# A decoder layer's first phase rebuilt as slots of one token tile

**Trace summary.** One profiled execution on the slowest core, in us unless ns is written; L12 is line 12 of the kernel. 1 busy time (PEld: TensorE's weight loads), 2 busy tenths in 40 slices (PEclk: granted clock), 3 DMA queues, 4 the chain that ended last, 5 costly groups with the idle time before them and its releaser, 6 DMA issues.

```text
span 1401.2 us, 20991 instructions; the slowest of 8 cores (1394.0 to 1401.2 us)
## 1 busy us (share of the span) xinstructions
PE 1247.0 (89%) x7944; PEld 699.3 (50%) x7944; DVE 633.1 (45%) x934; ACT 430.2 (31%) x716; POOL 80.5 (6%) x95
## 2 busy tenths in 40 slices
PE   1366999799999969999999888999999979999994
PEld 0242333444555636555555444555558854444783
DVE  0391566433056622299838596222226452122334
ACT  1371666300331336345820240111133032111003
POOL 1000000000020000011200000000000000000000
PEclk9957999855999989999999999999999999999997
DMA  8976000670057997510336622444244394543753
GB/s 185 217 151 104 1 1 3 134 117 1 1 100 175 223 214 161 127 31 13 50 95 117 139 58 38 74 77 69 31 65 62 46 206 88 80 60 46 87 65 121
DMA packets 116328, 127.12 MB, mean 91 GB/s; under 512 B 35782, under 2 KB 96838, under 8 KB 116199
## 3 DMA queue, kind: packets, MB, share of 16 engines
q0 software_dynamic: 70640, 67.64, 34.0%
q1 hardware_dynamic: 45591, 58.14, 14.0%
HBM read 171.20 MB, written 23.65 MB: 139 GB/s over the span
## 4 chain that ended last, share of the span: by engine, by line
PE 73%; DMA 9%; DVE 8%; issue 5%; ACT 3%; SPq 1%; DVEq 0%; POOL 0%; ACTq 0%; POOLq 0%
PE ps L344 21%; PE ps L627 11%; PE ps L621 11%; PE ps L651 9%; PE ps L439 4%; PE ps L455 4%; DMA ADA<-w_ada 3%; DMA qd<-Q 2%; PE ps L479 2%; PE ps L480 2%; PE ps L598 2%; ACT sqj L816 1%; PE ps L401 1%; DMA WS<-w_s 1%; PE ps L518 1%
## 5 line engine op out<-in xcount | busy, mean ns | idle before, releaser
L344 PE MATMUL ps<-hT,WH 128*128 128x512 bf16 (+1 forms) x1280 | 243.1, 349 | 0.3 <-ACT U L667 0.3
L621 PE MATMUL ps<-h2T,W 128*128 128x512 bf16 (+1 forms) x880 | 182.2, 350 | 7.1 <-DVE X L1132 4.2
L627 PE MATMUL ps<-h2T,W 128*128 128x512 bf16 (+1 forms) x880 | 181.4, 349 | 3.7 <-DVE X L1132 3.7
L1111 DVE TENSOR_TENSOR ACTB<-ps,SG 128x512 bf16<-128x512 f32 (+1 forms) x110 | 67.2, 611 | 251.6 <-PE ps L627 246.0
L344 PEld LDWEIGHTS ps<-hT,WH 128*128 128x128 bf16 x1280 | 114.8, 98 | 117.5 <-issue 3.9
L651 PE MATMUL ps<-W,ACTB 128*128 128x256 bf16 x1496 | 165.3, 273 | 3.5 <-DVE X L1132 1.6
L651 PEld LDWEIGHTS ps<-W,ACTB 128*128 128x128 bf16 x1496 | 146.1, 98 | 21.4 <-issue 4.7
L808 ACT ACTIVATE SG<-ps 128x512 f32<-128x512 f32 (+1 forms) x110 | 58.5, 533 | 256.6 <-PE ps L621 256.6
L621 PEld LDWEIGHTS ps<-h2T,W 128*128 128x128 bf16 x880 | 79.8, 98 | 92.3 <-issue 11.4
L627 PEld LDWEIGHTS ps<-h2T,W 128*128 128x128 bf16 x880 | 79.9, 98 | 88.9 <-issue 7.2
L455 PE MATMUL ps<-hT,W 128*128 128x512 bf16 (+1 forms) x320 | 64.1, 355 | 4.7 <-ACT U L713 4.7
(11 more groups left out here) (174 smaller groups left out, 1454.9 us busy)
## 6 DMA issues: line engine op xcount, KB each, us to landing
W<-w_ffn_in POOLq DMA_DIRECT2D x20, 1024.0 KB, 14.8
ADA<-w_ada POOLq DMA_DIRECT2D x6, 2048.0 KB, 28.9
W<-w_ffn_out POOLq DMA_DIRECT2D x8, 1408.0 KB, 13.2
xin<-xc SPq DMA_DIRECT2D x17, 512.0 KB, 13.1
X<-xp SPq DMA_DIRECT2D x17, 512.0 KB, 10.4
y<-X SPq DMA_DIRECT2D x17, 512.0 KB, 2.9
WH<-w_in POOLq DMA_DIRECT2D x8, 1024.0 KB, 10.2
xd<-GP SPq DMA_DIRECT2D x8, 712.0 KB, 7.1
```

The costliest lines, as they stand in the source:

```text
L344: m = pe.matmul(bank(b)[:, 0:w], lhsT=wh[:, k, (j % 4) * 128:(j % 4 + 1) * 128], rhs=src(k, s), start=k == 0, stop=k == KC - 1)
L621: m = pe.matmul(bank(bg)[:, 0:w], lhsT=wv[:, k, jj * 128:(jj + 1) * 128], rhs=h2T[:, k, l0:l0 + w], start=k == 0, stop=k == KC - 1)
L627: m = pe.matmul(bank(bu)[:, 0:w], lhsT=wv[:, k, 512 + jj * 128:512 + (jj + 1) * 128], rhs=h2T[:, k, l0:l0 + w], start=k == 0, stop=k == KC ...
L1111: dve.tensor_tensor(out=ACTB[:, j, l0:l0 + w], in0=bank(bu)[:, 0:w], in1=SG[n % 2][:, 0:w], op=ALU.mult).then_inc(*up("actb", g, j, li))
```

**Starting point.**

- time, median of 3 (lowest to highest): 1404.91 us (1401.9 to 1405.68)
- profiled execution: its time, and the span of its slowest core: 1402.2 us, 1401.2 us
- spans of the 8 cores: 1394.0 to 1401.2 us
- TensorE busy: 1247.0 us (89%)
- VectorE, ScalarE, GpSimd busy: 633.1, 430.2, 80.5 us
- the chain that ended last, by engine: PE 73%, DMA 9%, DVE 8%, issue 5%, ACT 3%

**Computes.**

```python
h = rmsnorm(x, g_norm1) * (1.0 + sc1) + sh1      # sc1, sh1: parts of silu(c) @ w_ada + b_ada
proj = h @ w_in + b_in                           # (D, 6 D), D = 1024
z, glu_in, gates = jnp.split(proj, [2 * W_A, 2 * W_A + 2 * W_B], axis=-1)
u, v = jnp.split(jax.nn.gelu(z), 2, axis=-1)
v = layernorm(v, ln_v_g, ln_v_b)                 # rows of the last chunk are an output too
# chunks of 128 positions, 4 head groups, w_s lower triangular:
mixed = jnp.einsum('gts,bcsgd->bctgd', w_s, v) + b_s
a = (u * mixed) @ w_pa + b_pa
```

**Patch.**

- The phase is a loop of 18 slots. Slot i multiplies v tile i, transposes tile i+3, multiplies two u groups (from slot 2 on) and mixes tile i-6; tiles 12 to 16 are mixed inside `gb`. The u groups go column block by column block of tokens.
- The first two `w_ada` blocks are loaded as four halves, then come the v weights and the u weights; x tiles beyond the third wait for halves of `w_ada`. Of the other blocks, 2 is loaded late in the loop, 3 and 4 after v's last outputs are stored, and 5 behind half of the next weights and the use of block 3, in GpSimd's queue.
- Each bias is one matmul of 128 rows, in which row 0 holds the high part, row 32 the low part and the rest zeros; in mixing it is one of 512 columns for four heads.
- Reciprocal roots are a power of -0.5 on GpSimd, in place of Sqrt on ScalarE and a reciprocal on VectorE; v's LayerNorm is applied in two fused VectorE operations.
- In the convolution, the buffers of `Q` go from 2 to 3 and those of `BT` from 3 to 2.

The core of the diff, engine by engine (TensorE, ScalarE, VectorE, GpSimd, SyncE, and at the end `Q`):

```diff
+    SLOTS = []
+    for i in range(NTT + 1):
+        us = []
+        if 2 <= i:
+            sq, q = (i - 2) // 4, (i - 2) % 4
+            us = [(sq, 2 * q), (sq, 2 * q + 1)]
+        if i == NTT:
+            us += [(4, j) for j in range(KC)]
+        SLOTS.append((i if i < NTT else None, us, [i - 6] if i >= 6 else []))
+    MIXTAIL = {1: 12, 3: 13, 5: 14, 7: 15, 9: 16}
...
+        def first_norm(tt):
+            p = tt + 1 if tt < 3 else 2
+            pe.wait_ge(*at("n1_xn", tt))
+            claim(2 * p, 2 * p + 1)
+            for c in range(KC):
+                m = pe.transpose(chunks(p)[:, c, :], XN[tt % 2][:, c * 128:(c + 1) * 128], ident32)
+            m.then_inc(*up("n1_tp", tt))
+            freed[2 * p] = freed[2 * p + 1] = ("hT", tt)
...
+        def mix(tt):
+            pe.wait_ge(*at("nB", tt))
+            for jg in range(2):
+                b = 6 + jg
+                claim(b)
+                pb = bank(b).rearrange("p (j t) -> p j t", j=4)
+                gi = 0 if tt < 16 else 1
+                bs = bsHL[:, gi, :].rearrange("p (g t) -> p g t", g=4)[:, 2 * jg:2 * jg + 2, :]
+                pe.matmul(pb.rearrange("p (g d) t -> p g d t", d=2), lhsT=onesz,
+                          rhs=bs.unsqueeze(2).to_broadcast([128, 2, 2, 128]), start=True, stop=False)
+                for jj in range(4):
+                    j = jg * 4 + jj
+                    m = pe.matmul(pb[:, jj, :], lhsT=nB[:, tt, j * 128:(j + 1) * 128],
+                                  rhs=(WT if tt < 16 else WTS)[:, j // 2, :], start=False, stop=jj == 3)
+                m.then_inc(*up("mix_mm", tt, jg))
+                freed[b] = ("mixed", tt, jg)
...
-        ada(0)
-        ada(1)
...
+        first_norm(0)
+        for blk in range(2):
+            pm = bank(blk)[:, 0:KC * 17].rearrange("p (j s) -> p j s", j=KC)
+            for h in range(2):
+                pe.wait_ge(*at(f"d_adb{2 * blk + h}"))
+                for j in range(4 * h, 4 * h + 4):
+                    for k in range(KC):
+                        m = pe.matmul(pm[:, j, :], lhsT=ADB[2 * blk + h][:, k, (j % 4) * 128:(j % 4 + 1) * 128], rhs=cT[:, k, :],
+                                      start=k == 0, stop=k == KC - 1)
+            m.then_inc(*up("ada_mm", blk))
+            freed[blk] = ("mod", blk, 0)
+            first_norm(1 + blk)
...
+        for i, us, ms in SLOTS:
+            if i is not None:
+                if i == 0:
+                    pe.wait_ge(*at("dve_prep", "bvL"))
                 pe.wait_ge(*at("hT", i))
                 for h in range(2):
+                    claim(2 + h)
+                    out = bank(2 + h)
+                    if i == 0:
+                        pe.wait_ge(*at(f"d_h{h}", "v"))
+                    pe.matmul(out, lhsT=onesz, rhs=bvHL[:, h * 512:(h + 1) * 512], start=True, stop=False)
                     for k in range(KC):
+                        m = pe.matmul(out, lhsT=hT[:, k, i * 128:(i + 1) * 128], rhs=WH[h][:, k, :], start=False, stop=k == KC - 1)
                 m.then_inc(*up("v_mm", i))
+                freed[2] = freed[3] = ("v_gelu", i)
+                if i + 3 < NTT:
+                    first_norm(i + 3)
...
+            for s, j in us:
                 t0, w = ST512[s]
                 if first_u:
...
+            for m_ in ms:
+                if m_ == 0:
+                    pe.wait_ge(*at("dve_prep", "bsL"))
+                    pe.wait_ge(*at("dve_prep", "WT"))
+                mix(m_)
...
-        n = 0
-        for tt in range(NTT):
-            gi = 0 if tt < 16 else 1
-            Wm = WT if tt < 16 else WTS
-            pe.wait_ge(*(at("dve_prep", "WT") if tt < 16 else at("pool_prep", "WTS")))
-            pe.wait_ge(*at("nB", tt))
-            for jg in range(2):
-                b = n % 4
-                n += 1
-                claim(b)
-                pb = bank(b).rearrange("p (j t) -> p j t", j=4)
-                for jj in range(4):
-                    j = jg * 4 + jj
-                    g = j // 2
-                    pe.matmul(pb[:, jj, :], lhsT=nB[:, tt, j * 128:(j + 1) * 128], rhs=Wm[:, g, :], start=True, stop=False)
-                    pe.matmul(pb[:, jj, :], lhsT=onesb[0:1, :], rhs=bsH[0:1, gi, g * 128:(g + 1) * 128], start=False, stop=False)
-                    m = pe.matmul(pb[:, jj, :], lhsT=onesb[0:1, :], rhs=bsL[0:1, gi, g * 128:(g + 1) * 128], start=False, stop=True)
-                m.then_inc(*up("mix_mm", tt, jg))
-                freed[b] = ("mixed", tt, jg)
...
+            if x in MIXTAIL:
+                if x == 9:
+                    pe.wait_ge(*at("pool_prep", "WTS"))
+                mix(MIXTAIL[x])
+            if x in (11, 18, 25):
+                ada(3 + (x - 11) // 7)
+            if x in (30, 33, 36, 39):
+                gq = (x - 30) // 3
...
-                act.activation(out=XN[i % 2], in_=XIN[i % NXIN], func=AF.Identity,
-                               scale=rstd[:, i:i + 1]).then_inc(*up("n1_xn", i))
...
-                    act.activation(out=rstd[:, 20 + t:21 + t], in_=mv[:, t % 2, 1:2], func=AF.Sqrt, bias=epsT[:, 0:1],
-                                   scale=1.0).then_inc(*up("v_sd", t))
...
+                    act.wait_ge(*at("nB", i - 2))
...
+            dve.scalar_tensor_tensor(out=vr, in0=vr, scalar=mv[:, t % 2, 0:1], in1=LVG, op0=ALU.subtract,
+                                     op1=ALU.mult).then_inc(*up("v_g", t))
+            dve.wait_ge(*at("v_g", t))
+            dve.wait_ge(*at("v_rs", t))
+            if t < 15:
+                dve.scalar_tensor_tensor(out=nB[:, t, :], in0=vr, scalar=rstd[:, 20 + t:21 + t], in1=LVB, op0=ALU.mult,
+                                         op1=ALU.add).then_inc(*up("nB", t))
+            else:
...
+        def rstd_of(tt):
+            pool.wait_ge(*at("n1_sq", tt))
+            pool.tensor_scalar(out=VEPS[:, 64 + tt:65 + tt], in0=ssum[:, tt:tt + 1], scalar1=1.0 / D, scalar2=EPS,
+                               op0=ALU.mult, op1=ALU.add).then_inc(*up("n1_ve", tt))
+            if tt == 0:
+                pool.wait_ge(*at("dve_prep", "zeros"))
+            pool.wait_ge(*at("n1_ve", tt))
...
+        for q in range(4):
+            pool.dma_start(out=ADB[q], in_=wa3[:, :, q * 512:(q + 1) * 512]).then_inc(*up(f"d_adb{q}", by=16))
+        for h in range(2):
+            pool.dma_start(out=WH[h], in_=wi3[:, :, 1024 + h * 512:1536 + h * 512]).then_inc(*up(f"d_h{h}", "v", by=16))
+        pool.dma_start(out=wview(1, KC, 1024), in_=wi3[:, :, 0:1024]).then_inc(*up("d_w1", "u", by=16))
...
-        pool.wait_ge(*at("ada_mm", 3))
+        pool.wait_ge(*at("nB", NTT - 1))
+        pool.wait_ge(*at("d_cvp"))
+        pool.wait_ge(*at("d_cvs"))
+        ada_load(3)
+        pool.wait_ge(*at("ada_mm", 2))
         ada_load(4)
-        ada_load(5)
-        pool.wait_ge(*at("u_mm", KC - 1, NST - 1))
+        pool.wait_ge(*at("u_mm", 4, KC - 1))
         tw_load(0)
         tw_load(1)
+        pool.wait_ge(*at("gb_mm", 3, NST - 1))
+        half_load("ga_mm", 0, wi3[:, :, 2048:3072])
+        pool.wait_ge(*at("ada_mm", 3))
+        ada_load(5)
         pool.wait_ge(*at("ada_mm", 5))
         pool.memset(GP[:, :, :, 0:2], 0.0)
         pool.memset(GP[:, :, :, 130:178], 0.0).then_inc(*up("gp0"))
-        pool.wait_ge(*at("gb_mm", 3, NST - 1))
-        half_load("ga_mm", 0, wi3[:, :, 2048:3072])
...
+        x_load(0)
+        x_load(1)
+        x_load(2)
+        for n, (src, name) in enumerate(((b_in[1:2, :], "bv"), (b_s, "bs"))):
+            sp.dma_start(out=r32[n][0:1, :], in_=src).then_inc(*up("d_" + name + "0", by=16))
+            sp.dma_start(out=r32[n][32:33, :], in_=src).then_inc(*up("d_" + name + "1", by=16))
         sp.dma_start(out=WS32, in_=w_s.rearrange("g t s -> t g s")).then_inc(*up("d_ws", by=16))
         sp.dma_start(out=A8, in_=w_s[:, 0:8, 0:8].rearrange("g b a -> b g a")).then_inc(*up("d_a8", by=16))
+        sp.wait_ge(*at("d_adb0"))
+        x_load(3)
+        sp.wait_ge(*at("d_adb2"))
+        x_load(4)
+        x_load(5)
+        sp.wait_ge(*at("pe_prep", "cc_tp"))
+        sp.dma_start(out=LVG, in_=ln_v_g.partition_broadcast(128)).then_inc(*up("d_lvg", by=16))
+        sp.dma_start(out=LVB, in_=ln_v_b.partition_broadcast(128)).then_inc(*up("d_lvb", by=16))
+        for tt in range(NXIN, NTT):
...
-                    act.wait_ge(*at(f"d_qd{i % 2}", i - 2))
+                if i >= 3:
+                    act.wait_ge(*at(f"d_qd{i % 3}", i - 3))
```

More of the change, by code:

```diff
@@ L176, in program @@
     O1 = sb("O1", [8, 4, 128], F32, OFF_S + 16384 + 640)
[L177 to L185, removed]
+    XIN = [sb(f"xin{i}", [128, D], F32, OFF_D + i * 4096) for i in range(NXIN)]
+    VR = [sb(f"vr{i}", [128, D], F32, OFF_D + 24576 + i * 4096) for i in range(2)]
+    WS32 = sb("WS32", [128, 4, 128], F32, OFF_D + 32768)
+    WTf = sb("WTf", [128, 4, 128], F32, OFF_D + 34816)
+    bvHL = sb("bvHL", [128, D], BF16, OFF_D + 36864)
+    bsHL = sb("bsHL", [128, 2, 512], BF16, OFF_D + 38912)
```

(190 more changed lines are left out.)

224 lines of the change are left out of this document (34 added, 190 removed).

**Estimate beforehand.** Loads were to bound the start until u near 72 us, then TensorE the slots until gb near 218 us. A gain of 133 us, less 6 and 10 us, plus 5 us, made -122 us: 1283 us, range 1262 to 1314 us.

**Outcome.** The kernel now needs 6.5% less time.

The changed kernel takes 0.9355 of the time before (95% interval 0.9329 to 0.9381): 1311.3 to 1316.0 us, against 1401.9 to 1405.7 us. The forecast was 1283 us, 1262 to 1314 us: the direction and most of the size came, and about 30 us of the expected gain did not, so that the time lies at the upper end of the range.

The account below looks back on a forecast made before the run.

Parts of the forecast that it names:

- slots are TensorE's: In the slot loop, TensorE was to be the limit, with 9.3 us a slot against some 8.5 us of VectorE.
- The price of mixing a tile: Mixing of 12 tiles in the slots was to cost about 0.9 us each at full clock.
- The feared way to a slower kernel: Slot hand-offs leave TensorE gaps, the clock stays at half, the 138 us double: 1421 us; slower had chance 0.04.
- full clock for the new mixing: In the slots, mixing was counted at full clock, about 0.9 us a tile, against 76 us at half clock before.
- u was to start near 72 us: At the beginning, some 13 MB of loads at 188 GB/s were to take 70 us before the u groups.
- three v tiles done by the time the u weights are there: Slots 0 and 1 and v of slot 2 were to be done while u waits for its loads.
- 146 had been counted: TensorE's work from u's start to gb: 138 us, rounded up by 8 us for gaps and block 2 of w_ada.
- 218 us: The start of gb, directly behind the slots, near 218 us and not at 351, a gain of 133 us.
- what is given back: Time lost from gb on: 6 us for five mixes and one w_ada block, about 10 us for block 5.
- 10 us for block 5: In gb, a stall of about 10 us, its load queued behind weights released only at the twentieth gb group.
- the third `Q` buffer: In the convolution, it was to save 5 us of the 12.4 us wait.

**Why the prediction was right about the direction and 30 us too low.**

**What made the kernel faster: the form of the mixing's bias, 51 to 54 us of the 91.** With the bias as one 128-row matmul alone, in the old order of phases, the kernel took 1355.5 us against 1406.5 us; with the one-row form put back in the otherwise changed kernel it took 1366.9 us against about 1313 us. Both ways of asking give the same size. Two things lie in it. At full clock a mixing matmul with its two one-row biases took 0.38 us, 3.0 us a tile, where the new form takes 0.88 us a tile. And the one-row form goes with a lower clock: mixing before had TensorE busy throughout its 73.4 us at a granted clock of 0.50, the level of 1.2 GHz; the same phase with 128-row biases rose to 1.00 (2.4 GHz) and took 21.9 us, VectorE then being its limit.

**The other 40 us: the order of the phase, and v's bias.** With the one-row form kept in the mixing, the rest of the change took 1406.5 us to 1366.9 us. Transposes, preparation of the spatial weights, v, u and mixing overlap in the slots: from the first u group to the last it is 134.3 us with TensorE busy for 133.3, and `gb` begins at 252.7 us; with the bias form alone it began at 307.3 us. That is 55 us, of which 17 us are lost behind it. Part of it is again a form: half a v tile ended in two one-row matmuls of 512 columns before and begins with one 128-row matmul now. TensorE in one half, before and after (start, length, line):

```profile
126.62 1.90 PE L439 MATMUL ps<-W,hT 128*128 128x512 bf16 x8
128.45 0.39 PE L441 MATMUL ps<-bvH,onesb 1*128 1x512 bf16 x1
128.68 0.37 PE L442 MATMUL ps<-bvL,onesb 1*128 1x512 bf16 x1
128.98 2.33 PE L455 MATMUL ps<-hT,W 128*128 128x512 bf16 x10
```

```profile
102.79 0.38 PE L442 MATMUL ps<-bvHL,onesz 128*128 128x512 bf16 x1
103.00 1.89 PE L444 MATMUL ps<-WH,hT 128*128 128x512 bf16 x8
104.73 0.38 PE L442 MATMUL ps<-bvHL,onesz 128*128 128x512 bf16 x1
```

By the starts a half takes 2.36 us before and 1.94 us after, which makes some 14 us over 34 halves (an estimate; no run changed this alone). The other parts (roots on GpSimd, fused LayerNorm, early preparation) were not taken apart either.

**Right: slots are TensorE's.** The forecast gave a slot 9.3 us of TensorE and 8.5 us of VectorE. Slots with mixing take 9.1 us, those without 8.2, at a clock of 1.00; in that stretch TensorE waits 1 us, and VectorE is busy for 82 of the 100 us from 100 to 200 us. The price of mixing a tile, about 0.9 us at full clock, came too (0.88). The feared way to a slower kernel, hand-offs that leave gaps and keep the clock at half as in the mixing before, did not come. Its reason was wrong: the mixing before had no gaps, and its half clock came with the one-row form, since the same phase with the other form was granted the full clock. The forecast took full clock for the new mixing without having seen this; to that extent its largest gain came true by luck.

**Mis-sized: u was to start near 72 us and started at 91 us.** The forecast divided 13 MB of loads by 188 GB/s, a rate of a stretch in which plain x loads ran beside the weights. The rate over all loads came (183 GB/s in the first 90 us, over 16.5 MB, some 3 MB of them x tiles that had not been counted), but it is not what the weights wait for. The v and u weights, 4.2 MB, took 35 us after the halves of `w_ada` (50.2 to 85.4 us), and still 31 us when the later x tiles were held back, which helped them by only 3 us and cost a wait for a tile. The forecast also had three v tiles done by the time the u weights are there: the halves of the v weights landed at 68 and 74 us, and the third tile ran until 91 us. So 13 of the 19 us are the landing and 6 us that tile. They are offset by 12 us in the slots (134 us where 146 had been counted).

**The step that was missing: `gb` cannot begin when u ends.** The sum let `gb` follow the last u group at 218 us. In the trace u ended at 225.6 us and `gb` began at 252.7 us, because the loads of its weights, free to go at about 212 us, stood on GpSimd's queue behind two roots that wait for the end of v's LayerNorm on VectorE. Moving the roots to GpSimd is what put them ahead of the loads, and the forecast has no term for their place in that queue. With the loads put first the wait vanished, yet the kernel became only 6 to 9 us faster, as mixing tiles and blocks 3 and 5 of `w_ada` then came late instead. With block 5's load put ahead of other weights the kernel took 1297.0 us, and with the three blocks multiplied five groups later 1288.9 us.

**Right: what is given back.** Forecast 6 us for mixing and a block in `gb` and 10 us for block 5, less 5 us for the third `Q` buffer, 11 us in all. Measured from the beginning of `gb` to the end: 12.3 us more than before, with 12.8 us of wait for block 5; the waits for `Q` fell from 13.8 us to 4.0 us. The third buffer was not tried alone; with two buffers and the new bias form they were 12.3 us.

The sum of 1283 us thus came close to this work with the loads in a better order: the same kernel with three changes of order is at 1288.9 us. That it is so close is in part luck, for there `gb` began at 229.5 us, 11 us after the forecast's 218 us, and the rest took about 6 us less than the forecast had counted. The forecast failed in taking the weights of `gb` as loaded when their buffers come free, and those of u at the mean rate of all loads.

**What to carry to other kernels.**

A bias given as short one-row matmuls between full ones can cost far more than its columns: try it as 128 rows, padded with zeros, and 512 columns at once, as here, and look at the granted clock of the stretch in both forms. When an engine that issues loads also gets compute, read its program as a queue: for each load, ask which instruction ahead of it waits longest, and compare the issue time with the time at which the buffer came free. When a wait is removed and little time comes back, look at the next transfer in the same queue before doubting the cause.

**What the runs showed of the hardware.**

- Two one-row matmuls of 128 columns between 128-row ones: 0.38 us for the group of three at a granted clock of 1.00 and 0.54 us at 0.50, where four 128-row matmuls of the same width took 0.22 us behind their bias. The trace of the one-row form shows the weight load of the next matmul starting only as the matmul starts (131.17 us and 131.18 us), while in the new form the four loads follow one another from the start of the 512-column bias (127.42 to 127.85 us). The Trainium skill, "TensorE: Matmul & The Clock Gate", section "Back-to-back issue gap", gives about 56 ns for an isolated matmul of 128 columns at full clock and some 81 ns in a sustained stream with a weight load for each. The four of the new form took 55 ns each, as the first figure has it; the one-row mixture, at 125 ns each, is above both. Its section "LDWEIGHTS (loading the stationary operand)" says that a weight load takes the same time however few its rows; the loads agree, 0.09 to 0.10 us for one row and for 128.
- A stretch in which the profile counts TensorE as busy without a pause can be granted half the clock: 0.50 in all of the one-row mixing before, and a mean of 0.57 in the 3.5 us behind a mixing of 2.9 us when the one-row form was put back in the slots. One-row matmuls alone do not bring this: with a pair of 512 columns at the end of each half of a v tile, the v and u stretch before was granted 0.97. The same page, section "What's actually happening", has the clock follow how busy TensorE has been; by the profile's busy time these rows do not follow it.
- With the later x tiles held back, loads that cast weights to bf16 moved about 135 GB/s from 51 to 82 us with little beside them. From 52 to 75 us all loads came to 154 GB/s there, at a DMA share of 1.02; in the changed kernel, with plain x loads beside the weights, they came to 219 GB/s at 1.06: a full DMA share says little about the bytes that come through.
